# The two gates of a mixer stage multiplied as plain float32 instead of as split parts

### Which function is being tuned?

```python
def _mixer(h, w_in, ...):
    proj = h @ w_in
    q, k, v, g_ret, glu_a, glu_b, gate_a, gate_b = jnp.split(proj, IN_SPLITS, axis=-1)
    ...                                     # retention of q, k, v gives y, normalised per head
    branch_a = (y * jax.nn.silu(g_ret)) @ w_ret_o
    u = glu_a * jax.nn.sigmoid(glu_b)
    u = _depthwise_conv(u, conv_w, conv_b)
    u = jax.nn.silu(_layer_norm(u, conv_norm_g, conv_norm_b))
    branch_b = u @ w_conv_o
    merged = jax.nn.sigmoid(gate_a) * branch_a + jax.nn.sigmoid(gate_b) * branch_b
    return merged @ w_out

def reference(...):
    ...
    y = _mixer(h, *mixer_w, rope, st_f, st_b)
    lat = lat + g1 * _rms_norm(y, gain[1])
    h = _modulate(_rms_norm(lat, gain[2]), sh2, sc2)
    lat = lat + g2 * _rms_norm(_peer(h, *peer_w), gain[3])
```

### What does the change do?

The units of `ga` and `gb` become of the kind "pe" and go through `gate_unit`, as those of `g` do. The parts of the own tokens (`mx_own_hi`, `mx_own_lo`), the two instructions that made them and their semaphores are gone; two small tiles for the channel sums, which had lain inside `own`, get space of their own since `own` is now read until the gates are done.

```diff
@@ plan_units
-            plan += [((name, n), a[dram[name]][n], "pe" if name in ("g", "v") else "split")]
+            plan += [((name, n), a[dram[name]][n], "pe" if name in ("g", "v", "ga", "gb") else "split")]
@@ mix
-        own_hi, own_lo = (p.sb("mx_own_" + x, [P, KT, P], F32R) for x in ("hi", "lo"))
+        chan, chan_mean = (p.sb("mx_chan_" + x, [P, P])[:] for x in ("sums", "mean"))
-        chan, chan_mean = (own[:, KT - 1 - n, 0:P] for n in range(2))
-        own_high, own_low = p.sem("mx_own_high"), p.sem("mx_own_low")
@@ mix, scalar
-                if (name, i) == ("g", 3):
-                    s.activation(own_hi[:], own[:, :, OWN], ACT.Copy).then_inc(own_high, 1)
@@ mix, vector
-                if (name, i) == ("x", 0):
-                    dve.wait_ge(own_high, 1)
-                    v.tensor_tensor(own_lo[:], own[:, :, OWN], f32(own_hi[:]), ALU.subtract).then_inc(own_low, 1)
@@ mix, tensor
-            def gate_unit(n, i):
+            def gate_unit(n, name, i):
 
                 stream.wait_loaded(pe, n)
                 w = stream.whole(n, KT // 2)
                 for j in range(KT // 2):
                     k = i % 2 * (KT // 2) + j
-                    mm = nc.tensor.matmul(bank_of(f"g{i // 2}")[:], own[:, k, OWN], w[:, j, :], start=(k == 0), stop=(k == KT - 1))
+                    mm = nc.tensor.matmul(bank_of(f"{name}{i // 2}")[:], own[:, k, OWN], w[:, j, :], start=(k == 0), stop=(k == KT - 1))
                 mm.then_inc(stream.pe_read, 1)
-                    if (name, i) == ("ga", 0):
-                        pe.wait_ge(own_low, 1)
-                    if name == "g":
-                        gate_unit(n, i)
+                    if name in ("g", "ga", "gb"):
+                        gate_unit(n, name, i)
```

More of the change, by code:

```diff
@@ L1434, in _ @@
                         wait_bank(pe, f"{name}{i // 2}")
-                    x_hi, x_lo = {"ret": (t_hi[0], t_lo[0]), "conv": (t_hi[1], t_lo[1]), "out": (t_hi[1], t_lo[1])}.get(name, (own_hi, own_lo))
-                    if (name, i) == ("ga", 0):
-                        pe.wait_ge(own_low, 1)
                     if (name, i) == ("conv", 0):
@@ L1443, in _ @@
                         pe.wait_ge(t_low, 3 + i)
-                    if name == "g":
-                        gate_unit(n, i)
+                    if name in ("g", "ga", "gb"):
+                        gate_unit(n, name, i)
                     else:
+                        x_hi, x_lo = {"ret": (t_hi[0], t_lo[0]), "conv": (t_hi[1], t_lo[1]), "out": (t_hi[1], t_lo[1])}[name]
                         project_unit(nc, pe, stream, n, bank_of(f"{name}{i // 2}")[:], x_hi, x_lo, slice(0, P), i % 2)
```

### Where does the old version spend its time?

How to read it: one execution, slowest core, us unless ns; L and a number is a source line. 1 busy time by engine, 2 the same in 40 slices (tenths; PEclk the granted TensorE clock), 3 DMA queues, 4 the chain that set the end, 5 groups by cost and what they waited for, 6 DMA issues and landing times. The chain is left out here.

```text
span 872.9 us, 7927 instructions; the slowest of 8 cores (863.2 to 872.9 us)
## 1 busy us (share of the span) xinstructions
PE 688.1 (79%) x2656; PEld 427.6 (49%) x2656; DVE 571.0 (65%) x1400; ACT 214.8 (25%) x411; POOL 217.7 (25%) x187
## 2 busy tenths in 40 slices
PE   6889995899999799979982986767677676676664
PEld 1268894688885588758661332324242322222221
DVE  1365359989884757579749776666666576655554
ACT  2365201212114510588622020202020201000001
POOL 0011220626151000000004443333333243333320
PEclk9999998899999999999996999999999999989998
DMA  8993657555546931589947999999999999999994
GB/s 276 342 297 108 186 163 235 210 184 197 210 188 208 336 158 49 193 287 316 339 183 261 332 345 343 336 328 336 344 343 321 341 343 340 333 338 342 344 329 166
DMA packets 37497, 236.36 MB, mean 271 GB/s; under 512 B 6224, under 2 KB 6608, under 8 KB 10960
## 3 DMA queue, kind: packets, MB, share of 16 engines
q0 software_dynamic: 19008, 134.23, 45.1%
q1 hardware_dynamic: 17296, 96.38, 32.7%
q10 hardware_dynamic: 1152, 5.24, 1.9%
HBM read 235.29 MB, written 0.54 MB: 270 GB/s over the span
## 5 line engine op out<-in xcount | busy, mean ns | idle before, releaser
L1794 PE MATMUL pr_acc<-pr_row,pr_diagonal 128*128 128x512 f32 x512 | 257.2, 632 | 121.6 <-DVE pr_diagonal L1731 117.9
L1580 POOL DMA_INDIRECT pr_row<-in_experts,pr_expert x124 | 136.9, 1104 | 416.5 <-PE pr_acc L1794 209.3
L1794 PEld LDWEIGHTS pr_acc<-pr_row,pr_diagonal 128*128 128x128 f32 x512 | 90.1, 194 | 285.0 <-DVE pr_diagonal L1731 212.4
L1721 DVE SCALAR_TENSOR_TENSOR pr_row<-pr_row,h 128x1024 f32<-128x1024 f32 x128 | 156.7, 1224 | 101.1 <-DMA pr_row<-in_experts,pr_expert 100.8
L1564 ACT ACTIVATE pr_acts<-pr_dots 128x1 f32<-128x1 f32 x128 | 25.9, 203 | 305.9 <-DVE pr_row L1721 305.9
L1731 DVE TENSOR_SCALAR pr_diagonal<-ident,pr_acts,pr_gates 128x128 f32<-128x128 f32 x128 | 49.0, 383 | 35.0 <-ACT pr_acts L1564 34.8
L349 DVE SCALAR_TENSOR_TENSOR conv<-padded,taps,conv 128x128 f32<-128x128 f32 x240 | 68.5, 366 | 0.0
L269 PE MATMUL at_k_bank<-h_hi,st_hi 128*128 128x512 f32 x128 | 53.2, 416 | 7.7 <-DVE at_tmp L668 6.4
L689 DVE SCALAR_TENSOR_TENSOR st_raw<-st_raw,c_row 128x1024 f32<-128x1024 f32 x32 | 49.2, 1587 | 10.4 <-DMA st_raw<-in_w_mod_late 10.4
L270 PE MATMUL at_k_bank<-h_lo,st_hi 128*128 128x512 f32 x128 | 51.5, 402 | 0.0
L271 PE MATMUL at_k_bank<-h_hi,st_lo 128*128 128x512 f32 x128 | 51.4, 401 | 0.0
(11 more groups left out here) (294 smaller groups left out, 993.5 us busy)
## 6 DMA issues: line engine op xcount, KB each, us to landing
st_raw<-in_w_mod_late SPq DMA_DIRECT2D x16, 1024.0 KB, 7.1
mod_space<-in_w_mod SPq DMA_DIRECT2D x8, 1024.0 KB, 17.0
st_raw<-in_w_glu SPq DMA_DIRECT2D x8, 1024.0 KB, 6.5
st_raw<-in_w_query SPq DMA_DIRECT2D x5, 1024.0 KB, 13.3
st_raw<-in_w_k SPq DMA_DIRECT2D x4, 1024.0 KB, 6.6
st_raw<-in_w_q SPq DMA_DIRECT2D x4, 1024.0 KB, 6.5
st_raw<-in_w_g SPq DMA_DIRECT2D x4, 1024.0 KB, 6.3
st_raw<-in_w_conv_o SPq DMA_DIRECT2D x4, 1024.0 KB, 9.1
```

The costliest lines, as they stand in the source:

```text
L1580: nc.gpsimd.indirect_dma_start(rows[at % RING], None, a["experts"], bass.IndirectOffsetOnAxis(ap=expert[:, ORDER[at]:ORDER[at] + 1], axis= ...
L1721: v.scalar_tensor_tensor(out=u, in0=u, scalar=1.0, in1=h2[:], op0=ALU.mult, op1=ALU.mult, accum_out=dots[:, slot:slot + 1]).then_inc(dotte ...
L1794: nc.tensor.matmul(acc[half][:], diagonal[at % DIAGONALS][:], rows[at % RING][:, D + half * HALF:D + (half + 1) * HALF], start=(at == 0), ...
```

### How long did it take before?

| what | value |
|---|---|
| median of 3 runs | 875.35 us (873.89 to 876.23) |
| the profiled execution's own time | 874.76 us |
| its span, slowest core (all cores 863.2 to 872.9) | 872.9 us |
| TensorE busy | 688.1 us (79%) |
| VectorE busy | 571.0 us (65%) |
| ScalarE busy | 214.8 us (25%) |
| GpSimd busy | 217.7 us (25%) |
| moved by DMA | 236.36 MB, 271 GB/s in the mean |
| gates' units on TensorE | about 365 to 397 us |
| `conv`, `ret` and `out` units on TensorE | about 397 to 435 us |
| DMA share and rate, 466 to 866 us (expert stage) | 0.97, 331 GB/s |

### What happened to the run time?

Change in run time: -0.45%.

| | kernel before | kernel changed |
|---|---|---|
| median of 7 executions | 876.20 us | 872.12 us |
| the profiled execution's own time | 874.76 us | 872.24 us |
| its span on the slowest core | 872.9 us | 870.3 us |
| TensorE busy | 688.1 us | 693.1 us |
| VectorE busy | 571.0 us | 550.6 us |

The ratio of the times is 0.9955, with a 95% interval of 0.9942 to 0.9967: the kernel is faster by 0.45%, about 4 us. The forecast was 864.5 us with a range of 860.5 to 869.5.

The account below looks back on a forecast made before the run. Cheaper gate products and dropped splitting would gain 13 to 14 us at the first conv product; nearly full DMA, 54 us of loads plus 5, would leave 11 us, passed to the end: 864.5 us, range 860.5 to 869.5.

Parts of the forecast that it names:

- The step that failed: Gates' products on TensorE: a k-step costs 0.44 us in float32 against 0.70 split, so work falls from about 22 to 14 us.
- What limited the stage before: Gates' stage, 365 to 397 us: TensorE busy 25.5 us of 32, VectorE and ScalarE 27 each, all close to the limit.
- The convolution branch: Norm and silu come sooner: part for first conv product ready near 381 us, not 392.8; product starts near 383, not 396.9.
- DMA: a second step that was off: Loads to the last out unit: 17.3 MB at 321 GB/s, 54 us, to 419; plus 5, TensorE ends near 424, not 435.2.
- The way to a slower kernel: Gate buffers freed only after TensorE reads them, so later loads start late and conv, ret, out wait: 879 us; slower 0.03.
- The passage to the end: Expert stage behind, bound by its gathers, only starts earlier, so the 11 us gain passes through to the end.

### Why was the prediction right in direction and wrong in size?

**The main cause.** The gain was 4 us because the change removes 6.5 us in which TensorE waited for the split weights, and then TensorE itself is the limit: a float32 product of 128x128 with 128x512 (one k-step, 128 rows of weights) costs it 0.86 us, not the 0.44 of the forecast. The gates are 32 such products, and the trace of the changed kernel shows 64 matmuls, 0.43 us apart, without a gap: a stage of 27.3 us on all eight cores by the starts of its rows (27.7 with the last row), TensorE busy for all of it at full clock. When half of these products were left out, the stage shrank to 17.5 us.

**The step that failed.** The forecast was that TensorE's work in the two gates would fall from 22 to 14 us, at 0.44 us for a k-step. It had read 13.97 us for 32 from the float32 units of `g` in the trace before and taken the 32 for k-steps. It was the number of matmul rows. `g` is 4 units of 4 k-steps, 16 products, so a k-step took 13.97/16 = 0.87 us. The split form would have given the warning: both gates together, 8 units, have 32 rows for each of their three products, so 32 rows for the 4 units of `g` cannot be one for each k-step. By the right price the gates in float32 are 32 x 0.87 = 27.9 us of TensorE's work, against 22.4 us for 96 split products 0.233 us apart: the change makes TensorE's work longer by some 5 us, and the forecast had it shorter by 8. The stage then goes from 31.9 to about 28 us and the kernel to about 872 us, which is what was measured. The direction came out right by the waits alone: by the same sum, a TensorE without idle time before would have made the kernel slower.

The same price can be worked out from the Trainium skill. In FP8 and Floating Point Precision, section TensorE Precision Notes, it says that true FP32 takes "4 passes through PE array", and TensorE: Matmul & The Clock Gate, section "Wait — 56ns, not 53.3ns?", puts a warm matmul of 512 columns at 215.7 ns. The estimate from the two pages is 4 x 215.7 = 0.863 us for a k-step; the trace, with two rows of 0.43 us, agrees.

**What limited the stage before.** The prediction put the splitting on VectorE and ScalarE beside TensorE as close to the limit, and that was seen rightly. With a third of TensorE's products in the gates left out of the kernel before, the kernel took 875.4 to 876.9 us beside 876.3, the stage went only from 31.9 to 31.3 us, and TensorE waited longer for the splits. It is ScalarE that comes first in the chain: from 374 us on it is busy almost without a gap, and before the longest wait its silu of the convolution branch, with the load of an activation table ahead of it, stands between two splits, so that VectorE waits 2.3 us for the upper parts and TensorE 3.2 us for the lower ones. ScalarE and VectorE of the kernel before:

```profile
380.06 1.28 ACT L1141 ACT_TABLE_LOAD   x1
381.35 3.19 ACT L1141 ACTIVATE conv<-conv,conv_cols 128x128 f32<-128x128 f32 x8
384.45 1.99 ACT L203 ACTIVATE st_hi<-st_raw 128x1024 fp32r<-128x1024 f32 x2
...
385.52 2.36 DVE L217 TENSOR_TENSOR st_lo<-st_raw,st_hi 128x1024 fp32r<-128x1024 f32 x2 [2.29 <-ACT st_hi L203]
```

Whether another order of ScalarE's work would have removed that wait without float32 products was not tried.

The gain of the change is made of this idle time alone. On the slowest core TensorE was idle for 6.5 of 31.9 us before (25.4 busy) and not at all after. 6.5 us of waiting removed and 2.3 us of busy time added (27.7 with the last float32 row) leave 4.2 us. Busy time grew by less than 5 us because the waits had a second price. After the longest of them, 3.2 us before the split unit at 386.80 us, the granted clock fell, and seven products ran 0.43 us apart instead of 0.23, as the timeline of TensorE before shows:

```profile
386.80 0.50 PE L269 MATMUL mx_bank<-st_hi,mx_own_hi 128*128 128x512 f32 x1 [3.19 <-DVE st_lo L217]
...
387.90 0.63 PE L269 MATMUL mx_bank<-st_hi,mx_own_hi 128*128 128x512 f32 x1
388.32 0.63 PE L270 MATMUL mx_bank<-st_lo,mx_own_hi 128*128 128x512 f32 x1
...
390.46 0.49 PE L269 MATMUL mx_bank<-st_hi,mx_own_hi 128*128 128x512 f32 x1
```

From 386.80 to 390.46 nine products took 3.66 us, at 0.233 us they would have taken 2.1: 1.6 us, nearly all of it for the clock. The granted clock was 1.00 up to the first of them and 0.56 in the mean of these 3.66 us; from 387.47 on it was 0.50, the lower level of 1.2 GHz, and from 391 us on 1.00 again. The rest of the difference lies at the edges of the waits, where the first product takes 0.34 us to the start of the next and not 0.23 (376.67 to 377.01), and where the last one before a wait counts as busy for its whole 0.39 us. In the changed kernel the clock stays at 1.00 through the stage. The prediction did not count this; it works for the change. That such a wait brings the lower clock is read from the trace here, not isolated by a run.

**The convolution branch.** The prediction had the parts of the normed convolution ready about 16 us after the stage's start. They were ready after 17.7 us in the changed kernel. With half of the gates' products left out they were ready after 16.0 us, and the first `conv` product started after 17.5 us (forecast 18). This step held, but it was not the limit in the changed kernel, where TensorE reaches that product 9.6 us after its parts are ready.

**DMA: a second step that was off.** The prediction let the loads set the end, 59 us after the stage's start: 54 us until the last `out` unit has landed, and 5 for splitting it and its products. In the changed kernel the loads never set it: the distance was 66.0 us, and the stretch behind the gates has one wait for a load, 0.6 us. With half of the gates' products left out they did, and the distance was 61.4 to 63.7 us, so this sum was 2.4 to 4.7 us too small. On the core with 61.6 us the last unit had landed after 52.7 us, about as forecast, but 8.9 us followed and not 5, mostly the splitting and the products of the last two units, and the waits for loads lay earlier, mostly at the units of `ret` (8.2 of 10.4 us). So even at the price of 0.44 us the kernel would not have reached 864.5: with half of the products it took 869.75 us (one execution). Of the 7 us that the forecast missed, the price of the product thus accounts for 2.3 to 4.6 us (66.0 against 61.4 to 63.7) and this sum for the rest.

**The way to a slower kernel**, loads that start late because a gate's buffer is freed later, cost next to nothing in the changed kernel: TensorE has its next unit in place throughout the stage, and the one wait for a load behind it is 0.6 us.

**The passage to the end** held: the expert stage starts earlier by what the mixer stage gained. The stage's lengths shrank by 4.25 us and the medians by 4.08.

### What carries over to other kernels?

Divide a row's time by the number of products in the program, not by the number of rows: a float32 product stands in the trace as two matmuls. Three split products (0.70 us) are cheaper for TensorE than one plain float32 product (0.86 us), so plain float32 pays only where the splitting engines keep TensorE waiting; here one gate's worth of it already removed most of the waits, and the second gate added next to nothing (66.1 against 66.0 us from the first gate product to the last `out` bank). When one engine's work is taken off the path, work out the other engines' own sums for the stage first: the largest of them is the least that the new length can be.

### What did the runs show of the hardware?

A row's start can come before its turn. Where the last gate is in float32 and `conv` follows split, the second `conv` product starts 0.64 us after the first (393.86 to 394.50), otherwise 0.24; and the stretch from the first `conv` product on takes 38.7 us in the changed kernel and with only the second gate in float32, against 38.3 us before and with only the first. This looks like a cost of 0.4 us for the change of type, but it is none: the last float32 row starts at 393.8, as the trace after says,

```profile
L1365 PE MATMUL mx_bank<-weights,own x24: 592/592/592, 366.6 to 393.8; 128*128 128x512 f32 x24
```

and one float32 row (0.43) and one float32r product (0.23) are just the time from there to 394.50. What the second stretch seems to lose, the gates' stage had seemed to gain.

A pass of a float32 product is, by an estimate, no slower than a float32r product: if a k-step is four passes, a row of 0.43 us has two, 0.215 us each, against the 0.233 us between split products. The rows do not show the passes themselves.
